# A two-layer transformer trunk on one core: row maxima taken one branch at a time, more zero products ahead of the first projection, and three reorderings on TensorE

## What was changed

The row maxima of the two long query tiles (384 and 512 keys) in layer 1 are taken by one reduction per branch, each with a signal of its own, and the causal mask of a branch is added right after that branch's scores. Some ScalarE instructions there signal without waiting for their own signal. The zero products become 29 ahead of the first transposes and 1, 6, 2 and 4 behind the four halves of the first two tiles. The transposes of the eighth head's output move from ahead of the output projection's third unit into its middle. In layer 0's embedding gate the first unit of the second tile is computed ahead of the last unit of the first tile. In `cross`, passes of the next unit's product are put ahead of transposes.

```diff
-WARM = 24
+WARM = (29, 1, 6, 2, 4)
@@ ScalarE, group
                     for c in range(2):
-                        act.wait_ge(S["gnegmax_done"], step(h, k) + 1)
+                        act.wait_ge(S["gnegmax_done"], 2 * step(h, k) + c + 1)
...
-                        signal(act.activation(gp[:, k % 2, c, 0:n], score_columns(k)[:, c, :], ACT.Exp,
-                                              bias=nm[:, qt, c:c + 1],
-                                              accum_out=sums[:, h % 2, qt, c:c + 1]),
-                               "gprobs_done", 2 * step(h, k) + c + 1)
+                        act.activation(gp[:, k % 2, c, 0:n], score_columns(k)[:, c, :], ACT.Exp,
+                                       bias=nm[:, qt, c:c + 1],
+                                       accum_out=sums[:, h % 2, qt, c:c + 1]).then_inc(S["gprobs_done"], 1)
...
-                    signal(act.activation(gpT[:, k % 2, 0, 0:n], A[2][:, 0:n], ACT.Copy), "gpTa_done",
-                           step(h, k) + 1)
+                    act.activation(gpT[:, k % 2, 0, 0:n], A[2][:, 0:n], ACT.Copy).then_inc(S["gpTa_done"], 1)
@@ VectorE, group
                 def gmaxima(h, k):
-                    maxima(ORDER[k], 2 * (k % 2), "gscores_done", "gnegmax_done", step(h, k), score_columns(k))
+                    qt, both = ORDER[k], score_columns(k)
+                    if qt < 2:
+                        dve.wait_ge(S["gscores_done"], 2 * step(h, k) + 2)
+                        dve.tensor_reduce(nm[:, qt, :], both, AX.X, ALU.max, negate=True)\
+                            .then_inc(S["gnegmax_done"], 2)
+                        return
+                    for c in range(2):
+                        dve.wait_ge(S["gscores_done"], 2 * step(h, k) + c + 1)
+                        dve.tensor_reduce(nm[:, qt, c:c + 1], both[:, c, :], AX.X, ALU.max, negate=True)\
+                            .then_inc(S["gnegmax_done"], 1)
@@ TensorE, by_tile (called with ahead=True in layer 0's embedding alone)
                 for t in range(TT):
-                    if free:
+                    if free and not (ahead and t == 1):
                         free(t)
                     for n in units:
+                        if ahead and t == 0 and n == units[-1]:
+                            free(1)
+                            of_tiles(U, units[0], (1,), banks, lhs_hi, lhs_lo, n_k)
+                        if ahead and t == 1 and n == units[0]:
+                            continue
                         if t == 0:
                             weights(U + n + 1)
@@ TensorE, cross
                 first_tiles(0)
-                transposes(q, 2)
-                first_tiles(1)
-                transposes(q, 3)
-                first_tiles(2)
+                if q == 3:
+                    first_tiles(1, (0, 1))
+                    transposes(q, 2)
+                    first_tiles(1, (2,))
+                    transposes(q, 3)
+                    first_tiles(2)
+                else:
+                    transposes(q, 2)
+                    first_tiles(1)
+                    first_tiles(2, (0,))
+                    transposes(q, 3)
+                    first_tiles(2, (1, 2))
@@ TensorE, start
-            for _ in range(WARM):
-                pe.matmul(B[3], warm[:, 0:P], warm[:, :], start=True, stop=True)
+            warmed(WARM[0])
...
+                if t < 2:
+                    for b, bank in enumerate(xT_banks(0, t)):
+                        pe.wait_ge(S["xn_done"], 2 * t + b + 1)
+                        for k in range(4):
+                            m = transpose(bank[:, k * P:(k + 1) * P], normed(0, t)[:, (4 * b + k) * P:(4 * b + k + 1) * P])
+                        m.then_inc(S["xT_done"], 1)
+                        warmed(WARM[2 * t + b + 1])
@@ TensorE, output projection of layer 0
-            by_unit(U, range(1, 3), B, oT0_hi, oT0_lo, KT, last_head)
+            by_unit(U, range(1, 2), B, oT0_hi, oT0_lo, KT)
+            weights(U + 3)
+            for c in range(2):
+                if c == 1:
+                    turn_o(DIFF_HEADS - 1)
+                for t in range(TT):
+                    m = tokens(B[t], (U + 2) % RING, c, oT0_hi, oT0_lo, 4 + c, t, KT)
+            m.then_inc(S["units_done"], 1)
@@ TensorE, group scores of the two long tiles
                         for K in (Kh, Kl):
                             pe.matmul(both[:, c, :], Q[h][:, tok(qt)], K[:, c, 0:n], start=K is Kh, stop=False)
-                    for c in range(2):
                         pe.matmul(both[:, c, n - P:n], ident_b[:, :], causal_b[:, :], start=False,
                                   stop=True).then_inc(S["gscores_done"], 1)
```

More of the change, by code:

```diff
@@ L794, in group @@
                 act.wait_ge(S["units_done"], PLAN["group"] + 4 * g + 4)
-                signal(act.activation(vT[:, :], A[2], ACT.Copy), "vT_done", g + 1)
+                act.activation(vT[:, :], A[2], ACT.Copy).then_inc(S["vT_done"], 1)
                 gexps(*seq[0])
                 act.wait_ge(S["cpT_done"], g + 1)
-                signal(act.activation(pcT[:, :, :], A[1].rearrange("p (t n) -> p t n", t=TT), ACT.Copy),
-                       "cpTc_done", g + 1)
+                act.activation(pcT[:, :, :], A[1].rearrange("p (t n) -> p t n", t=TT), ACT.Copy)\
+                    .then_inc(S["cpTc_done"], 1)
                 act.wait_ge(S["vTt_done"], g + 1)
                 v3 = A[0].rearrange("p (t n) -> p t n", t=TT)
-                signal(act.activation(Vg[:, :, :], v3, ACT.Copy), "vg_done", g + 1)
+                act.activation(Vg[:, :, :], v3, ACT.Copy).then_inc(S["vg_done"], 1)
                 gexps(*seq[1])
@@ L1011, in _, with maxima @@
                            4 * half + t + 1)
-            def maxima(qt, b, scores, negmax, step, columns=None):
+            def maxima(qt, b, scores, negmax, step):
                 n = (qt + 1) * P
                 dve.wait_ge(S[scores], 2 * step + 2)
-                if columns is None:
-                    columns = banks_b[:, b:b + 2, 0:n]
-                signal(dve.tensor_reduce(nm[:, qt, :], columns, AX.X, ALU.max, negate=True), negmax, step + 1)
+                signal(dve.tensor_reduce(nm[:, qt, :], banks_b[:, b:b + 2, 0:n], AX.X, ALU.max, negate=True), negmax, step + 1)
             def mix(h, p, qt):
@@ L1336, in of_tiles, with by_tile @@
                 return m
-            def by_tile(U, units, banks, lhs_hi, lhs_lo, n_k, within, at, free=None):
+            def by_tile(U, units, banks, lhs_hi, lhs_lo, n_k, within, at, free=None, ahead=False):
                 for t in range(TT):
-                    if free:
+                    if free and not (ahead and t == 1):
                         free(t)
                     for n in units:
+                        if ahead and t == 0 and n == units[-1]:
[3 more added lines that the diff above has]
+                            continue
                         if t == 0:
@@ L1355, in cross, with first_tiles @@
             def cross(U, q, part):
[L1358 to L1366, removed]
+                def first_tiles(n, passes=(0, 1, 2)):
+                    if 0 in passes:
+                        pe.wait_ge(S["w_hi_done"], U + n + 1)
+                        part(n, 0, (0,))
+                    if 1 in passes:
+                        if n == 0:
+                            pe.wait_ge(S["nlo_done"], 8 * q + 4)
+                        part(n, 0, (1,))
+                    if 2 in passes:
+                        weights(U + n + 1)
+                        part(n, 0, (2,))
                 pe.wait_ge(S["nhi_done"], 8 * q + 4)
                 first_tiles(0)
-                transposes(q, 2)
-                first_tiles(1)
-                transposes(q, 3)
-                first_tiles(2)
+                if q == 3:
[10 more added lines that the diff above has]
+                    first_tiles(2, (1, 2))
                 pe.wait_ge(S["nlo_done"], 8 * q + 8)
@@ L1437, in within, with warmed @@
                         transposes(q, t - 2)
-                by_tile(Ub - 4, range(4, 8), B, nT_hi, nT_lo, KT, within, 2, free)
+                by_tile(Ub - 4, range(4, 8), B, nT_hi, nT_lo, KT, within, 2, free, ahead=q is not None)
             pe.wait_ge(S["warm_ready"], 1)
-            for _ in range(WARM):
-                pe.matmul(B[3], warm[:, 0:P], warm[:, :], start=True, stop=True)
+            def warmed(n):
+                for _ in range(n):
+                    pe.matmul(B[3], warm[:, 0:P], warm[:, :], start=True, stop=True)
+            warmed(WARM[0])
             pe.wait_ge(S["consts_ready"], 5)
             for t in range(TT + 1):
-                if t < TT:
+                if t < 2:
[5 more added lines that the diff above has]
+                        warmed(WARM[2 * t + b + 1])
+                elif t < TT:
                     transposes(0, t)
@@ L1599, in last_head @@
             def last_head(n):
-                if n == 2:
-                    turn_o(DIFF_HEADS - 1)
```

## The program it belongs to

```python
for i in range(2):
    hn = rms_norm(x, norm_gains[i, 0])
    y = diff_attention(hn, ...) if i == 0 else nsa_attention(hn, ...)
    x = x + rms_norm(y, norm_gains[i, 1])
    x = x + rms_norm(conv_ffn(rms_norm(x, norm_gains[i, 2]), ...), norm_gains[i, 3])
    gate = sigmoid(rms_norm(x, ple_norm_g[i]) @ ple_gate_w[i])
    x = x + gate * (p[i] @ ple_proj_w[i])

# inside nsa_attention, for each head, two dense branches here (selected blocks and window):
    o_s = masked_softmax(q @ ks.T * scale, causal) @ vs
    o_w = masked_softmax(q @ kw.T * scale, causal) @ vw
# inside diff_attention, after the heads:
    return o.reshape(B, S, H * dv) @ w_out
```

## The kernel as it stood

| | |
|---|---|
| time, median of 3 runs (lowest to highest) | 1486.77 us (1486.64 to 1486.95) |
| profiled execution | 1486.48 us, span 1484.7 us |
| TensorE busy | 1458.0 us, 98% of the span |
| VectorE, ScalarE, GpSimd busy | 719.7, 711.5, 687.1 us |
| TensorE busy in 0 to 20 us, granted clock | 15.96 us, 0.83 |
| TensorE busy in 900 to 1130 us, granted clock | 224.16 us, 1.00 |
| TensorE busy in 1440 to 1485 us, granted clock | 40.05 us, 0.99 |

### One profiled run, no edit

How to read it: one execution, slowest core, us unless ns; L and a number is a source line. 1 busy time by engine, 2 the same in 40 slices (tenths; PEclk the granted TensorE clock), 3 DMA queues, 4 the chain that set the end, 5 groups by cost and what they waited for, 6 DMA issues and landing times.

```text
span 1484.7 us, 23343 instructions
## 1 busy us (share of the span) xinstructions
PE 1458.0 (98%) x7494; PEld 1205.4 (81%) x7494; DVE 719.7 (48%) x1258; ACT 711.5 (48%) x1295; POOL 687.1 (46%) x982
## 2 busy tenths in 40 slices
PE   8999999999999999999999999999999999999998
PEld 6877777888888888888888788888888888888887
DVE  6477774644434300345486767673643444400053
ACT  5245556644444423456464646464654444423262
POOL 5544446665655655364321111203465655655452
PEclk9999999999999999999999999999999999999999
DMA  6311113333222223142410100101233222233221
GB/s 231 105 66 57 57 43 114 128 99 99 86 103 94 99 100 99 57 173 81 143 58 15 44 29 28 40 17 43 100 104 103 90 99 99 95 103 100 85 99 57
DMA packets 38139, 127.80 MB, mean 86 GB/s; under 512 B 6208, under 2 KB 6976, under 8 KB 37824
## 3 DMA queue, kind: packets, MB, share of 16 engines
q1 hardware_dynamic: 32832, 117.46, 23.6%
q10 hardware_dynamic: 5248, 9.55, 1.9%
HBM read 124.90 MB, written 2.10 MB: 86 GB/s over the span
## 4 chain that ended last, share of the span: by engine, by line
PE 41%; issue 33%; POOL 21%; DVE 2%; ACT 2%; DMA 1%; POOLq 0%; SPq 0%; DVEq 0%; ACTq 0%
POOL w_lo L317 21%; PE banks_a L1299 21%; PE banks_a L1309 8%; PE banks_b L1309 7%; PE banks_b L1486 2%; PE banks_a L1505 1%; PE banks_a L1272 1%; DMA x<-in_x 1%; ACT y L384 0%; DVE xn L845 0%; PE banks_b L1489 0%; PE banks_b L1272 0%; ACT w_hi L381 0%; ACT pT L638 0%; DVE amix L1032 0%
## 5 line engine op out<-in xcount | busy, mean ns | idle before, releaser
L317 POOL TENSOR_TENSOR w_lo<-w_raw,w_hi 128x256 fp32r<-128x256 f32 x864 | 657.8, 793 | 737.0 <-ACT w_hi L381 736.7
L381 ACT ACTIVATE w_hi<-w_raw 128x1024 fp32r<-128x1024 f32 x216 | 228.5, 1061 | 271.9 <-PE banks_b L1309 116.2
L1299 PE MATMUL banks_a<-nT_hi,w_hi 128*128 128x512 f32 (+1 forms) x968 | 343.7, 376 | 0.0
L1299 PE MATMUL banks_a<-nT_lo,w_hi 128*128 128x512 f32 (+1 forms) x968 | 342.6, 375 | 0.7 <-DVE nT_lo L851 0.7
L1299 PE MATMUL banks_a<-nT_hi,w_lo 128*128 128x512 f32 (+1 forms) x968 | 341.3, 374 | 0.1
L1299 PEld LDWEIGHTS banks_a<-nT_hi,w_lo 128*128 128x128 f32 x968 | 173.3, 188 | 32.5 <-POOL w_lo L317 0.3
L1299 PEld LDWEIGHTS banks_a<-nT_lo,w_hi 128*128 128x128 f32 x968 | 173.4, 188 | 31.7 <-DVE nT_lo L851 0.9
L1299 PEld LDWEIGHTS banks_a<-nT_hi,w_hi 128*128 128x128 f32 x968 | 173.3, 188 | 31.8 <-ACT nT_hi L414 0.3
L923 DVE SCALAR_TENSOR_TENSOR y<-banks_a,conv,y 128x511 f32<-128x511 f32 x88 | 66.0, 750 | 217.7 <-ACT y L507 217.2
L507 ACT ACTIVATE y<-banks_a,conv 128x512 f32<-128x512 f32 x88 | 68.6, 779 | 206.7 <-PE banks_a L1299 206.6
L1020 DVE TENSOR_REDUCE nm<-banks_b 128x2 f32<-128x256 f32 (+2 forms) x96 | 79.2, 824 | 22.1 <-PE banks_b L1489 10.1
(11 more groups left out here) (275 smaller groups left out, 2364.8 us busy)
## 6 DMA issues: line engine op xcount, KB each, us to landing
w_raw<-in_w SPq DMA_DIRECT2D x216, 512.0 KB, 3.2
g_pre<-in_gains ACTq DMA_DIRECT2D x6, 512.0 KB, 4.9
x<-in_x SPq DMA_DIRECT2D x4, 512.0 KB, 8.5
g_post<-in_gains ACTq DMA_DIRECT2D x4, 512.0 KB, 5.3
out<-x SPq DMA_DIRECT2D x8, 256.0 KB, 2.0
pe_raw<-in_pT ACTq DMA_DIRECT2D x2, 512.0 KB, 5.2
w1k<-in_w ACTq DMA_DIRECT2D x1, 1024.0 KB, 7.0
w1v<-in_w ACTq DMA_DIRECT2D x1, 1024.0 KB, 7.4
```

Source lines behind the costliest of these rows:

```text
L317: pool.tensor_tensor(w_lo[slot][:, cols], w_raw[k % RAW][:, cols], w_hi[slot][:, cols].bitcast(F32), ALU.subtract).then_inc(S["w_lo_done"], 1)
L381: act.activation(w_hi[u % RING][:, :], w_raw[u % RAW][:, :], ACT.Copy).then_inc(S["w_hi_done"], 1)
L1299: m = pe.matmul(bank[:, cols], w[:, k * P:(k + 1) * P], r[:, k, cols], start=(k, pas) == (0, 0), stop=(k, pas) == (KT - 1, 2))
```

## A guess before measuring

TensorE was taken to bound the kernel, 1458.0 of 1484.7 us busy, leaving about 27 us idle. Terms summed to 9.3 us, cut to 7.3 because some waits only move: 1479.5 us, range 1476.3 to 1483.4.

## On the chip

The edit saved 1.0% of the run time.

| | before | after |
|---|---|---|
| time, median of 5 runs (lowest to highest) | 1486.77 us (1485.63 to 1486.95) | 1471.86 us (1470.67 to 1472.02) |
| ratio, 95% interval | | 0.9899 (0.9885 to 0.9914) |
| span of the profiled execution | 1484.7 us | 1470.2 us |
| TensorE busy, instructions | 1458.0 us, 7494 | 1455.9 us, 7512 |

The account below looks back on a forecast made before the run.

Parts of the forecast that it names:

- the groups counted at 5 us: Layer 1, 512-key tiles: reductions by branch start exponentials up to a microsecond sooner, winning 5 of 7.0 us of TensorE waits.
- Some waits will only move: Whole kernel: some of the waits removed would reappear elsewhere, so 7.3 us was taken off instead of the sum of 9.3.
- The first long tile of a group keeps most of its wait: Layer 1, first 512-key tile of each group: other ScalarE work holds it, so most of its wait stays.
- The clock at the start: First twelve products, 5.0 us at the low clock: zero products fill the gaps between transposes, 2.8 us at full clock; 1.7 counted.
- The small reorderings: Eighth head's turning, embedding gate weights and transposes in the norms: moved work covers TensorE waits; 0.8, 0.6 and 1.2 us.
- the eighth head's turning: Transposes of the eighth head's output, in the output projection: TensorE waits 0.9 us once; 0.8 us counted as saved.
- the weights of the embedding gate: Layer 0's embedding gate: TensorE waits 0.9 us once for weights; 0.6 us counted as saved.
- the transposes after norms: Transposes in the norms: TensorE waits 2.3 us; 1.2 counted, as the fourth tile's later turning leaves its low part less cover.
- The way to a slower end: 32 split reductions cost VectorE 4.8 us together; its copies hold TensorE and shorter cover adds waits: 1490 us; slower, chance 0.03.

## Afterwards

### Why the prediction was too small

**The main cause.** The row maxima by branch and the dropped self-waits of ScalarE in layer 1's groups saved 11.1 of the 14.5 us by which the span shrank: with these two and the place of the masks put back and the rest of the change kept, the kernel took 1482.18 us, and its groups 280.17 us, as before the change (280.22), against 269.07 us with them. Both shorten the chain from a tile's scores over maximum, exponentials and a copy to its transposes, for which TensorE waited. With only one of the two kept the groups still became 8.7 us shorter (the maxima by branch) or 7.7 us (the dropped self-waits).

**The step that failed: the groups counted at 5 us.** The prediction took 7.0 us of listed waits for the exponentials, kept most of them for the first long (512-key) tile of each group, and left 5. The groups became 11.1 us shorter. The mechanism that it named was right: at the later 512-key tiles the first exponential starts 0.9 us sooner, and their waits are gone. Counted from one tile's transposes to the next, the steps that end at these twelve tiles became 6.5 us shorter together, those at the 384-key tiles 4.4 us, the two around the first long tiles 0.5 us and the stretches between the groups' steps 1.1 us; the other steps became 1.4 us longer, most of it where the masks now stand between the scores. The term was too small for three reasons.

- The waits as listed are not what a wait costs. At the later 512-key tiles the list has about 0.38 us, and the step that ends there is 0.53 us or more shorter without the wait. The missing 0.15 us fit the last product ahead of the wait: a value product of 64 columns counts as busy for 0.27 us, though sixteen in a row take 1.90 us, one every 0.11. Where the next instruction is late, the difference of 0.16 us (an estimate from these figures) counts as busy time. So TensorE's idle time in the groups fell by 8.4 us (10.6 to 2.3, from the first transposes to the last values) and the same stretch by 11.1 us (252.4 to 241.3). The Trainium skill, "Perfetto Trace Analysis", section "Tensor Engine Instruction (MATMUL, LD_WEIGHTS)", says that the end time of TensorE's instructions is estimated by the profiler. The trace agrees: what was called busy was partly waiting.
- Nothing was counted for the dropped self-waits, though the diff shows them. Without them a second exponential of 512 columns starts 0.68 us after the first instead of 0.81, and the copy behind it 0.66 us instead of 0.81. That is 0.29 us at a 512-key tile. With the dropped self-waits and without the maxima by branch the steps at the 384-key tiles of the last three heads became 0.1 to 0.3 us shorter as well.
- The 384-key tiles were left out. In three of a group's four heads they hardly stood in the list of waits (under 0.1 us each). In the last head they waited 0.4 us, but for the copies: these are four of the five waits in the row of 2.1 us for `gpT`, which the prediction did not count (the fifth stands at a 512-key tile). Their steps became 0.1 to 0.2 us shorter in three heads and 0.6 us in the last. These, too, lost time that counted as busy.

One reading was slightly off: 15 of the 16 listed waits for the exponentials stand at 512-key tiles, and one, of 0.2 us, at a 128-key tile.

**"Some waits will only move": true in part.** For this 2 us were taken off the sum of 9.3 us. At the later long tiles nothing moved: TensorE comes to the transposes 0.8 us after the copy is done, so no new wait arose. Outside the groups some waits did move, and the reorderings brought 1.7 us of the 2.6 us counted for them. Without this deduction and with the groups at 11.1 us the sum of the terms is 15.4 us; with the reorderings as measured it is 14.5 us, by which the span shrank.

**The first long tile of a group keeps most of its wait: right in size, not in place.** The two steps around it take 5.6 us instead of 5.7. But the waits of 0.4 to 0.7 us for the exponentials at this tile are gone. In their place TensorE waits 0.3 to 0.4 us for `gpT`, ScalarE's copy of the transposed exponentials, ahead of the 256-key tile behind it, and in three groups also 0.2 us for VectorE's `y` ahead of the value products.

**The clock at the start, counted at 1.7 us: right.** With the gaps filled by zero products the granted clock in the first 20 us is 1.00 instead of 0.83. That is the upper level, 2.4 GHz; before, the first products came 0.43 us apart, at the lower level's pace, after a stretch in which TensorE idled between transposes, and now they come 0.23 us apart. The first projection took 1.67 us less, with the short wait for the second unit's low weights that was expected (listed as 0.2 us).

**The small reorderings.** The prediction counted 0.8 us for the eighth head's turning, 0.6 us for the weights of the embedding gate and 1.2 us for the transposes after norms; they brought 0.4, 0.5 and 0.8 us. The eighth head's turning no longer waits 0.9 us, but the transposes at the end of the same stage wait 0.8 us for the norm, 0.7 us longer than before. The five starts after a norm gave 0.5 and 0.3 twice. They gave nothing in the first MLP, where the first pass of the third unit now stands ahead of the transposes: the wait of 0.4 us for the norm is gone, but TensorE waits 0.4 us for that unit's high weights and 0.3 us for its low ones. And they lost 0.3 us ahead of the compressed branch, where the waits for the normed tiles are 1.1 us instead of 0.8. These shares come from one trace each and hold to some tenths: the embedding of layer 0 took 60.2 us before and 59.4 us after, but 58.8 to 59.1 us in the traces of four kernels with the same code there.

**The way to a slower end did not come about.** The prediction feared that split reductions would cost VectorE 0.15 us more each and hold TensorE, for 1490 us. Two reductions of 512 columns take 1.29 us where one of both branches took 1.23, 0.06 us more, and VectorE is busy 720.4 us instead of 719.7. "If Scalar/Vector aren't saturated, but are causing bubbles on other engines, breaking up instructions may allow work to be completed sooner", says the Trainium skill, "Perfetto Trace Analysis", section "Optimizing Scalar/DVE Operations". The trace agrees: both engines are busy 48% of the span, and the split without the dropped self-waits saved 8.7 us in the groups.

**Open.** The last 2.3 us of idle time in the groups, most of it the waits of 1.5 us for `gpT` and 0.6 us for `y` at their first steps, were not pursued. The masks behind both branches save 0.87 us in the groups, but the times of the two kernels could not be told apart. A single zero-product or reordering edit was not run by itself; their shares are read from the stages.

### What to carry to other kernels

Where a chain over several engines ends just after TensorE is ready for it, price it from start to start, the step with the wait against the same work without it, and not from the listed idle time: short products ahead of a wait hide part of it. Count every edit that shortens the chain, the waits of an engine for its own signal too, and then cap their sum at the point where TensorE's own work takes over: here 8.7 and 7.7 us made 11.1 together. In a list of waits take every row of the stage, and look at what else was queued on the engine named: here the copy behind the exponentials was what TensorE started on.

### What the runs showed of the hardware

- A self-wait of ScalarE between two independent instructions cost 0.13 to 0.15 us each: 512-column exponentials with a sum followed each other every 0.81 us with it and every 0.68 us without.
- Splitting a reduction was nearly free where nothing waits between the halves: 1.23 us for 2 x 512 columns in one, 1.29 us for two of 512; 0.96 and 1.02 us with 384.
- Putting a bfloat16 mask product between the float32 scores of two branches is not free: with the masks between the branches TensorE took 4.21 us from a long tile's scores to its transposes, with both masks at the end 4.14 us, neither with a listed wait there. Whether the change of type or the short product costs it was not separated.
